# Weight tiles laid out in DRAM in the order of their SBUF tiles

### Which function is being tuned?

```python
xn = rms_norm(h, g)
q, k, v, a, b = split(xn @ w_in)              # w_in  2048 x 3584
attn = sliding_window_attention(rope(q), rope(k), v, sinks)
conv = silu(layer_norm(causal_depthwise_conv(a * sigmoid(b))))
h = h + concat(attn, conv) @ w_out            # w_out 2048 x 2048
h = h + relu(rms_norm(h) @ w_up)**2 @ w_down  # w_up  2048 x 8192, w_down 8192 x 2048
y = rms_norm(h)
```

### What does the change do?

The host now lays all weights out as one tensor of 43 tiles, each `[128, 8192]`: row p of a tile holds, one after the other, the 16 pieces of 512 floats that partition p gets. One transfer loads each tile. Before, a partition's share came from 16 places in DRAM, 2 KB each (for the four GLU tiles, two transfers with 1 KB pieces). Tiles, order, buffers, waits and arithmetic stay as they are.

```diff
-    w_in = din("w_in", [D, 3584])
-    w_out = din("w_out", [D, D])
-    w_up = din("w_up", [D, 8192])
-    w_down = din("w_down", [8192, D])
+    w_all = din("w_all", [43, 128, 8192])
...
-            tot[t % 2] += 32 if wt[0] == "ab" else 16
+            tot[t % 2] += 16
...
-            wt, k = wtiles[t], t % 2
+            k = t % 2
             if t >= 2:
                 e.wait_ge(*wlast[t - 2])
-            if wt[0] == "ab":
-                for part, c0 in ((0, 1536 + 256 * wt[1]), (1, 2560 + 256 * wt[1])):
-                    e.dma_start(out=W[k][:, :, part * 256:(part + 1) * 256],
-                                in_=w_in[:, c0:c0 + 256].rearrange("(kc p) n -> p kc n", p=128)).then_inc(d_w[k], 16)
-                return
-            wd, r0, c0 = {"qkv": (w_in, 0, 512 * wt[-1]), "out": (w_out, 0, 512 * wt[-1]),
-                          "up": (w_up, 0, wt[1] * 2048 + 512 * wt[-1]),
-                          "down": (w_down, wt[1] * 2048, 512 * wt[-1])}[wt[0]]
-            e.dma_start(out=W[k][:], in_=wd[r0:r0 + 2048, c0:c0 + 512].rearrange(
-                "(kc p) n -> p kc n", p=128)).then_inc(d_w[k], 16)
+            e.dma_start(out=W[k][:].rearrange("p a b -> p (a b)"), in_=w_all[t]).then_inc(d_w[k], 16)
...
+    w_all = np.empty((43, 128, 16, 512), f32)
+    for t, tile in enumerate(tiles):
+        w_all[t] = tile.reshape(16, 128, 512).transpose(1, 0, 2)
+    w_all = w_all.reshape(43, 128, 8192)
```

More of the change, by code:

```diff
@@ L1158 @@
     nc = _NC_CACHE["nc"]
-    w_in_ = np.ascontiguousarray(np.asarray(w_in, f32)[0])
-    w_out_ = np.ascontiguousarray(np.asarray(w_out, f32)[0])
-    w_up_ = np.ascontiguousarray(np.asarray(w_up, f32)[0])
-    w_down_ = np.ascontiguousarray(np.asarray(w_down, f32)[0])
+    wi, wo = np.asarray(w_in, f32)[0], np.asarray(w_out, f32)[0]
+    wu, wd_ = np.asarray(w_up, f32)[0], np.asarray(w_down, f32)[0]
+    tiles = [np.concatenate([wi[:, 1536 + 256 * i:1792 + 256 * i], wi[:, 2560 + 256 * i:2816 + 256 * i]], axis=1)
+             for i in range(4)]
+    tiles += [wi[:, 512 * i:512 * i + 512] for i in (2, 0, 1)] + [wo[:, 512 * i:512 * i + 512] for i in range(4)]
+    for s_ in range(4):
+        tiles += [wu[:, 2048 * s_ + 512 * i:2048 * s_ + 512 * i + 512] for i in range(4)]
+        tiles += [wd_[2048 * s_:2048 * s_ + 2048, 512 * i:512 * i + 512] for i in range(4)]
+    w_all = np.empty((43, 128, 16, 512), f32)
+    for t, tile in enumerate(tiles):
+        w_all[t] = tile.reshape(16, 128, 512).transpose(1, 0, 2)
+    w_all = w_all.reshape(43, 128, 8192)
     gains = np.stack([np.asarray(norm_mix, f32)[0], np.asarray(norm_mlp, f32)[0],
@@ L1194 @@
             "masks": cst[hf][1], "ropecs": cst[hf][0], "convp": convp, "gains": gains, "sinks": sinks,
-            "w_in": w_in_, "w_out": w_out_, "w_up": w_up_, "w_down": w_down_,
+            "w_all": w_all,
         })
```

### What did one profiled run look like?

One profiled execution on the slowest core, in us unless ns is written; L12 is line 12 of the kernel. 1 busy time (PEld: TensorE's weight loads), 2 busy tenths in 40 slices (PEclk: granted clock), 3 DMA queues, 4 the chain that ended last, 5 costly groups with the idle time before them and its releaser, 6 DMA issues.

```text
span 1771.3 us, 22486 instructions; the slowest of 8 cores (1767.2 to 1771.3 us)
## 1 busy us (share of the span) xinstructions
PE 1585.6 (90%) x8420; PEld 813.3 (46%) x8516; DVE 608.8 (34%) x1024; ACT 371.1 (21%) x722; POOL 65.8 (4%) x66
## 2 busy tenths in 40 slices
PE   1489997888766996589999999999999999999997
PEld 1245553444222443256644466544566544565443
DVE  2449889344444223322212122222222222222226
ACT  3410000455566222121100011100011000111222
POOL 1000000000100000000000000000000000000000
PEclk9889998999799998789999999999999999999999
DMA  9704433743950543046444464544636354463635
GB/s 225 147 1 54 54 51 51 137 84 48 204 34 1 128 63 48 1 72 79 64 70 74 53 86 52 82 62 62 82 49 95 48 77 66 58 86 48 91 53 214
DMA packets 121544, 135.29 MB, mean 76 GB/s; under 512 B 18528, under 2 KB 116704, under 8 KB 117376
## 3 DMA queue, kind: packets, MB, share of 16 engines
q0 software_dynamic: 114864, 94.47, 41.2%
q1 hardware_dynamic: 6576, 39.38, 7.2%
HBM read 217.69 MB, written 15.99 MB: 132 GB/s over the span
## 4 chain that ended last, share of the span: by engine, by line
PE 78%; DVE 7%; issue 7%; ACT 6%; DMA 3%; DVEq 0%; ACTq 0%; POOL 0%; another core or an unknown queue 0%; POOLq 0%
PE pb L468 28%; PE pb L485 28%; PE pb L449 7%; PE pb L306 4%; PE pb L312 4%; PE pb L330 3%; DMA W<-w_in 3%; DVE den L901 1%; ACT den L655 1%; ACT den L653 1%; DVE AT L906 1%; PE pb L291 1%; DVE t L830 1%; DVE t L827 1%; DVE rt L845 1%
## 5 line engine op out<-in xcount | busy, mean ns | idle before, releaser
L468 PE MATMUL pb<-xT,W 128*128 128x384 bf16 x3072 | 501.0, 326 | 0.0
L485 PE MATMUL pb<-W,AT 128*128 128x512 bf16 x2256 | 494.8, 379 | 2.5
L468 PEld LDWEIGHTS pb<-xT,W 128*128 128x128 bf16 x3072 | 300.9, 98 | 199.7 <-issue 1.2
L485 PEld LDWEIGHTS pb<-W,AT 128*128 128x128 bf16 x2304 | 225.4, 98 | 271.4
L707 ACT ACTIVATE rtmp<-pb 128x384 f32<-128x384 f32 x192 | 94.3, 491 | 779.0 <-PE pb L468 779.0
L982 DVE TENSOR_TENSOR AT<-rtmp 128x384 bf16<-128x384 f32 x192 | 107.3, 559 | 395.8 <-ACT rtmp L707 395.8
L991 DVE TENSOR_TENSOR h<-h,pb 128x512 f32<-128x512 f32 x144 | 99.1, 688 | 377.1 <-PE pb L485 377.1
L449 PE MATMUL pb<-W,AT 128*128 128x512 bf16 x563 | 137.0, 406 | 1.1 <-issue 0.7
L375 PE MATMUL pb<-W,xT 128*128 128x512 bf16 x436 | 101.1, 383 | 7.5 <-DVE rt L845 7.1
L789 DVE SCALAR_TENSOR_TENSOR acc<-UT,convp,acc 128x1024 f32<-128x1024 bf16 x80 | 102.2, 1277 | 0.0
L449 PEld LDWEIGHTS pb<-W,AT 128*128 128x128 bf16 x576 | 59.6, 104 | 76.6 <-issue 17.5
(11 more groups left out here) (121 smaller groups left out, 852.2 us busy)
## 6 DMA issues: line engine op xcount, KB each, us to landing
W<-w_up POOLq DMA_DIRECT2D x16, 2048.0 KB, 20.9
W<-w_down POOLq DMA_DIRECT2D x16, 2048.0 KB, 17.3
xs<-xin SPq DMA_DIRECT2D x10, 1024.0 KB, 11.5
h<-xin SPq DMA_DIRECT2D x9, 1024.0 KB, 12.9
W<-w_in POOLq DMA_DIRECT2D x8, 1024.0 KB, 28.0
W<-w_out POOLq DMA_DIRECT2D x4, 2048.0 KB, 17.5
y<-h SPq DMA_DIRECT2D x8, 1024.0 KB, 4.2
W<-w_in POOLq DMA_DIRECT2D x3, 2048.0 KB, 17.4
```

Of the source, the lines that this page charges most:

```text
L468: ins = e.matmul(bank[:, 0:384], W[tile % 2][:, kc, fc * 128:(fc + 1) * 128], xT[:, kc, 128 + tg * 384:128 + (tg + 1) * 384], start=(kc == ...
L485: ins = e.matmul(PB[6 + k][:], AT[:, c, (b - 1) * 128:b * 128], W[tile % 2][:, c, :], start=(c == 0), stop=(c == 15))
```

### How fast was the old version?

| | before |
|---|---|
| time, median of 3 (us) | 1772.88 (1772.44 to 1838.47) |
| profiled execution, time (us) | 1772.83 |
| its span, slowest core (us) | 1771.3 |
| spans of the 8 cores (us) | 1767.2 to 1771.3 |
| TensorE matmul busy | 1585.6 us, 90% |
| VectorE, ScalarE busy | 608.8 us, 371.1 us |
| DMA moved | 135.29 MB in 121544 packets |
| granted TensorE clock, mean by core | 0.964 to 0.968 |

### What was predicted before the run?

It took TensorE to bound almost all of the span, so the change acts only on the first 60 us: minus 2.4 to plus 15 us, taken as plus 6, 1779 us, range 1768 to 1790.

### Faster or slower?

Slower: a run takes 1.3% more time than it did.

The change makes the kernel slower: 1795.67 us (median of 4, 1795.14 to 1796.42) against 1773.0 us, a ratio of 1.0129 with a 95% interval of 1.0109 to 1.0149, or some 22.7 us. (Disturbed runs of the kernel before, such as its 1838.47 us, are left out of the ratio.)

A forecast was written before the change was run, and what follows sets the result against it.

The forecast's parts named there:

- later loads neither give nor cost time: MLP: TensorE busy 997.27 of 1011.00 us, so faster loads buy nothing and slower ones cost nothing until landings grow by half.
- the small wait of 2.4 us for the first weights: Before the first GLU matmul: an earlier first weight tile gives back at most 2.4 us, to 1770 us.
- a packet with a 32 KB run takes about 1.6 us: Weight queue at the start: estimated as 16 times the 0.10 us of a packet with 2 KB runs.
- the engines take the two queues in turn: Start: if so, sixteen weight packets per engine (26 us) go in between those of the first two input blocks.
- the blocks then follow at 7 us each: Start, after block 1 lands: square, scale, transpose and eviction run at 7 us a block.
- the delay stays to the end: After the GLU starts: ACT and DVE pace the blocks, so its delay of some 5 to 15 us stays.
- its term: Start: the second input block lands at about 30 to 36 us, and the GLU starts some 5 to 15 us later.
- plus 6 us: Whole kernel: the net change taken from the range minus 2.4 to plus 15, giving 1779 us.
- the small gain: Start: the first GLU matmul's wait for the first weight tile goes, at most 2.4 us.
- The forecast's own price: Start: sixteen packets for each engine of the first two weight tiles, 26 us, put between the first two input blocks' packets.

### Why the forecast had the side right and the size wrong

**The main cause.** The first two weight tiles hold back the input blocks that share the DMA engines with them in the first 45 us, and the first GLU matmul has to wait for those blocks to be squared, scaled and transposed. It starts 22.86 us later, which is all of the loss of 22.7 us. From 12 to 20 us, where both DMA queues are full, a weight packet took 1.63 us after the change and 0.07 us before (16.7% of 16 engines for 8 us, over 312 packets). With the first two tiles alone put back to pieces of 2 KB, and the other 41 left in runs of 32 KB, the kernel took 1773.09 us, 1.0002 of the time before (interval 0.9991 to 1.0013), against 1.0129 for the change.

**What held.**
- That later loads neither give nor cost time: from the first GLU matmul to the end it is 1720.9 us before and 1721.6 us after, and TensorE is busy 997.27 and 997.28 us of the same 1011 us of the MLP.
- That the small wait of 2.4 us for the first weights goes: it did. It gave back 1.57 us, since the first GLU matmul, which waited 2.41 us for its weights, now waits 0.84 us for an eviction of the last input block it needs.
- That a packet with a 32 KB run takes about 1.6 us, and that the engines take the two queues in turn: 1.63 us, and 67 packets of the weights against 66 of the other queue from 12 to 20 us.
- That the blocks then follow at 7 us each (ScalarE squared them at 44.67, 51.77 and on to 73.04 us) and that the delay stays to the end.

**The step that failed.** The mechanism was right and the size of its term wrong. The forecast said that the second input block (block 1) would land at about 30 to 36 us and that the GLU would start 5 to 15 us later, and it took plus 6 us as the sum of this loss and the small gain. Block 1 was squared at 44.67 us instead of 18.93, and the GLU started 22.86 us later. The delay adds up from the timelines: 44.67 - 18.93 = 25.74 us for block 1, less 1.31 us because the four blocks after it took 28.37 us (to 73.04) instead of 29.68 (to 48.61), less 1.57 us because the GLU starts 0.25 us after the last of these squares has begun instead of 1.82, when it waited for weights. That is 22.86 us. The forecast's own price comes near it when it is put on top of the time that block 1 took without it: 18.93 + 26 = 44.9 us (an estimate). The second weight tile, issued at 3.2 us, landed 40.7 us later, just ahead of block 1; all sixteen long packets of an engine had gone first.

Three things made the term too small.
1. A turn was counted as the weight packet alone, 26 us for sixteen. A pair of packets took 1.92 us, so sixteen turns, the input packets with them, are 30.7 us.
2. Only the input blocks were counted as taking turns. The 16 attention sinks, copied to all 128 partitions, stand ahead of them in the queue, and their packets, 64 B each, waited for turns too. They landed 17.6 us after their issue instead of 9.5, and with the sinks loaded last block 0 was squared at 25.62 us instead of 35.75 and block 1 at 39.84 instead of 44.67. How many turns the other small loads ahead of the blocks took was not tested.
3. The number taken lay below the forecast's own mechanism. A second block at 30 to 36 us and four more at 7.1 us give a GLU at 58.6 to 64.7 us, 8 to 14 us late; plus 6 us lies near the middle of the forecast's own minus 2.4 to plus 15, with no row behind that choice.

**The weights themselves.** Over the whole span they took less engine time (the weight queue's share fell from 41.2% to 32.4%), and the first of them landed earlier. The early landing is what hurt: the engines were given to the transfers that nobody waited for long, at the cost of those at the head of the chain. Holding the first weight load back until three input blocks had landed moved the loss to the next two blocks, and the kernel took 1787.58 us.

### What carries over to other kernels?

Where two DMA queues are full at once, compare the packet lengths of the two and not only their bytes: in this kernel the packet counts were even, and the queue with the longer packets took the engines from the other. So read off first which transfer heads the chain there; give long runs to transfers that run alone or have slack, and short pieces to those that run beside a load that is waited for. And count everything queued ahead of that load, tiny transfers too, each packet as a turn.

### What did the runs show of the hardware?

The turns of the DMA engines go by packet, at a ratio of about one to one, over a wide range of sizes. From 12 to 20 us, a pair of packets (one of each of the two full queues) took 0.41 us with weight pieces of 1 KB, 0.49 us with 2 KB (259 and 262 packets), 0.70 us with 8 KB and 1.92 us with 32 KB. What the forecast had left out is that packets of 64 B wait for their turns too: moving 8 KB of them out of the way brought an input block 10.1 us forward. And the trace shows no packet of a 32 KB run broken off for the other queue: each is one record of 1.63 us on average, 67 of them against 66 packets of the other queue, and the weights kept 85.1% of the engines while a chain waited for the inputs.
